# Last norm: accumulator sums moved to GpSimd, the last product taken tile by tile

### What does this kernel compute?

```python
def hybrid_layer(h, ...):
    ...
    f = rmsnorm(h, norm_ff_w)
    return h + jnp.square(jax.nn.relu(f @ w_ff1)) @ w_ff2      # 1024 -> 4096 -> 1024

def second_block(...):
    ...
    return rmsnorm(h, final_norm_w)[:, N_META:]

def rmsnorm(x, w):
    return x * lax.rsqrt(jnp.mean(jnp.square(x), axis=-1, keepdims=True) + 1e-5) * w
```

### Which lines change?

GpSimd does the five adds of whole accumulators, each after the products that it needs are kept. VectorE keeps product 24 sooner after `hidden_lo(26)`, and product 25 after the sums into ACC 7. The four tiles of product 26 are taken between the sums of the last 512 tokens and their scalings; each tile of product 27 is followed at once by its scaling. ScalarE squares the first 512 features of the first 512 tokens when product 26 is kept, and gives their sum to `Ln` as its bias. The semaphore `sv_zero` counts GpSimd's adds.

```diff
@@ -810,6 +810,7 @@
         G0, K0, WH0 = 4 * L8 + CREDIT + 4, L8 + 2, L8 + 1
         HH0, HL0, SUM0 = 8, 16, NPROJ + NHID
         LASTF = NPROJ + NHID - 1
+        SUMMED0 = 7
         R11, R12, R22, R21 = range(4)
         R_IN = ((w_loaded[0], 8 * L8 + 16), (w_loaded[1], 8 * L8), (pw_loaded[0], 16 * (LASTF // 2) + 16),
                 (pw_loaded[1], 16 * ((LASTF - 1) // 2) + 16), (x_in[3], 32))
@@ -1183,6 +1184,13 @@
                     pool.wait_ge(head_scaled, HSUM0 + 4 * b + v + 1)
                     store_form(b, name, src)
 
+            def gather(d, s):
+                pool.tensor_tensor(ACC[d], ACC[d], ACC[s], ALU.add).then_inc(sv_zero, 1)
+
+            def kept_product(g):
+                for t in range(4):
+                    pool.wait_ge(kept[t], K0 + g + 1)
+
             def residual(dst, th, nh, s):
                 pool.dma_start(dst, x2_d.rearrange("(t p) d -> p t d", p=P)[:, 4 * th:4 * th + 4, nh * HALF:(nh + 1) * HALF]).then_inc(s, 16)
 
@@ -1194,6 +1202,15 @@
             residual(ACC[3], 0, 1, xb_in[1])
             pool.wait_ge(w_lo, WH0 + 7 * 2 + R_USED[R21])
             residual(QUARTER[1][:, :, :], 1, 1, meta_in)
+            kept_product(21)
+            gather(2, 1)
+            kept_product(22)
+            gather(3, 5)
+            kept_product(23)
+            gather(6, 1)
+            pool.drain()
+            gather(7, 6)
+            gather(3, 6)
 
         @block.scalar
         def _(act):
@@ -1820,11 +1837,20 @@
                 if g < 26:
                     weight_hi(g + 2)
             for v, t in enumerate(LAST_ROWS):
-                st = stats[:, t:t + 1]
+                st, first = stats[:, t:t + 1], stats[:, 32 + t:33 + t]
+                if v == 4:
+                    for u in range(4):
+                        act.wait_ge(kept[u], K0 + 27)
+                        act.activation(YQ[:, 0:HALF], Y[u][:, 0:HALF], ACT.Square, accum_out=stats[:, 32 + u:33 + u])
+                        act.drain()
+                        act.activation(stats[:, 32 + u:33 + u], stats[:, 32 + u:33 + u], ACT.Identity, scale=1.0 / DM, bias=1e-5)
                 act.wait_ge(y_ready, v + 1)
-                act.activation(YQ[:, :], Y[t][:, :], ACT.Square, accum_out=st)
+                if v < 4:
+                    act.activation(YQ[:, :], Y[t][:, :], ACT.Square, accum_out=st)
+                else:
+                    act.activation(YQ[:, HALF:DM], Y[t][:, HALF:DM], ACT.Square, accum_out=st)
                 act.drain()
-                act.activation(st, st, ACT.Ln, scale=1.0 / DM, bias=1e-5)
+                act.activation(st, st, ACT.Ln, scale=1.0 / DM, bias=1e-5 if v < 4 else first)
                 act.drain()
                 act.activation(st, st, ACT.Exp, scale=-0.5).then_inc(fin_rstd, 1)
 
@@ -2602,71 +2628,69 @@
             dve.wait_ge(*v_kept(LASTF))
             with_product(LASTF, 3, 6, out_ap(LASTF, 3)).then_inc(by_dve, 1)
 
-            def keep_product(g):
+            def keep_tile(g, t):
                 c, o = divmod(g, 7)
                 p_ = PRODUCT_OF[o]
-                if c == 0 and p_ in (2, 3, 4):
-                    dve.wait_ge(*{2: (xb_in[0], 144), 3: (xb_in[1], 144), 4: (late_gain, 48)}[p_])
+                a, b = ACC[p_][:, t, :], bank[4 * ((g + 1) % 2) + t]
+                dve.wait_ge(gp_done, G0 + 4 * g + t + 1)
+                if g >= 26:
+                    h = slice((g - 26) * HALF, (g - 25) * HALF)
+                    last = dve.tensor_tensor(Y[t][:, h], b, a, ALU.add)
+                elif p_ == 4:
+                    last = dve.tensor_tensor(a, a, b, ALU.subtract)
+                elif c == 0 and p_ in (1, 5, 6, 7):
+                    last = dve.tensor_copy(a, b)
+                else:
+                    last = dve.tensor_tensor(a, b, a, ALU.add)
+                last.then_inc(*((y_ready, 1) if g == 27 else (kept[t], 1)))
+
+            def keep_product(g):
+                if g in (1, 2, 3, 4, 5, 6):
+                    p_ = PRODUCT_OF[g]
+                    if p_ in (2, 3, 4):
+                        dve.wait_ge(*{2: (xb_in[0], 144), 3: (xb_in[1], 144), 4: (late_gain, 48)}[p_])
                 for t in range(4):
-                    a, b = ACC[p_][:, t, :], bank[4 * ((g + 1) % 2) + t]
-                    dve.wait_ge(gp_done, G0 + 4 * g + t + 1)
-                    if g >= 26:
-                        h = slice((g - 26) * HALF, (g - 25) * HALF)
-                        last = dve.tensor_tensor(Y[t][:, h], b, a, ALU.add)
-                    elif p_ == 4:
-                        last = dve.tensor_tensor(a, a, b, ALU.subtract)
-                    elif c == 0 and p_ in (1, 5, 6, 7):
-                        last = dve.tensor_copy(a, b)
-                    else:
-                        last = dve.tensor_tensor(a, b, a, ALU.add)
-                    if g == 27:
-                        last.then_inc(y_ready, 1)
-                        if t:
-                            final_scale(3 + t)
-                    else:
-                        last.then_inc(kept[t], 1)
+                    keep_tile(g, t)
 
             def final_scale(v):
                 t = LAST_ROWS[v]
                 dve.wait_ge(fin_rstd, v + 1)
                 dve.scalar_tensor_tensor(Y[t][:, :], Y[t][:, :], stats[:, t:t + 1], GF[:, :], ALU.mult, ALU.mult).then_inc(fin_ok, 1)
 
-            def gather(d, s):
-                dve.tensor_tensor(ACC[d], ACC[d], ACC[s], ALU.add)
-
-            for g in range(28):
+            for g in range(25):
                 weight_sum(g + 2)
-                if g < 27:
-                    weight_lo(g + 1)
-                    hidden_lo(g + 1)
+                weight_lo(g + 1)
+                hidden_lo(g + 1)
                 if g == 0:
                     hidden_sums(LASTF)
                 else:
                     keep_product(g - 1)
-                if g == 23:
-                    dve.drain()
-                    gather(2, 1)
-                elif g == 24:
-                    dve.wait_ge(meta_in, 32)
-                    dve.drain()
-                    gather(6, 1)
-                    gather(3, 5)
-                    dve.drain()
-                    gather(3, 6)
-                    dve.tensor_tensor(ACC[5], ACC[5], QUARTER[1][:, :, :], ALU.add)
-                elif g == 26:
-                    dve.drain()
-                    gather(7, 6)
-                    dve.drain()
-                    for t in range(4):
-                        dve.tensor_tensor(Y[4 + t][:, 0:HALF], ACC[4][:, t, :], ACC[7][:, t, :], ALU.add)
-                        dve.tensor_tensor(Y[4 + t][:, HALF:DM], ACC[5][:, t, :], ACC[7][:, t, :], ALU.add).then_inc(y_ready, 1)
-                elif g == 27:
-                    dve.wait_ge(own_gain, 32)
-                    for v in range(4):
-                        final_scale(v)
-            keep_product(27)
-            final_scale(7)
+            weight_lo(26)
+            hidden_lo(26)
+            keep_product(24)
+            dve.wait_ge(meta_in, 32)
+            dve.wait_ge(sv_zero, SUMMED0 + 2)
+            dve.tensor_tensor(ACC[5], ACC[5], QUARTER[1][:, :, :], ALU.add)
+            weight_lo(27)
+            hidden_lo(27)
+            dve.wait_ge(sv_zero, SUMMED0 + 4)
+            keep_product(25)
+            dve.drain()
+            for t in range(4):
+                dve.tensor_tensor(Y[4 + t][:, 0:HALF], ACC[4][:, t, :], ACC[7][:, t, :], ALU.add)
+                dve.tensor_tensor(Y[4 + t][:, HALF:DM], ACC[5][:, t, :], ACC[7][:, t, :], ALU.add).then_inc(y_ready, 1)
+                if t == 2:
+                    keep_tile(26, 0)
+            dve.wait_ge(own_gain, 32)
+            for v in range(4):
+                final_scale(v)
+                if v < 2:
+                    keep_tile(26, v + 1)
+            keep_tile(26, 3)
+            dve.wait_ge(sv_zero, SUMMED0 + 5)
+            for t in range(4):
+                keep_tile(27, t)
+                final_scale(4 + t)
 
         @block.tensor
         def _(pe):
```

More of the change, by code:

```diff
@@ L678, in build @@
         km_ok, km_turned, km_raw, v_turned = sem("meta_keys_kept"), sem("meta_keys_turned"), sem("meta_keys_raw"), sem("values_turned")
-        sv_zero, sv_ok, extra, extra_kept = sem("zeroed"), sem("sv_kept"), sem("meta_product_done"), sem("meta_product_kept")
+        sv_zero, sv_ok, extra, extra_kept = sem("zeroed_or_products_summed"), sem("sv_kept"), sem("meta_product_done"), sem("meta_product_kept")
         s_done, s_copied, s_max, s_exp, p_ready = sem("swa_scores"), sem("swa_copied"), sem("swa_max"), sem("swa_exp"), sem("swa_probs")
```

### What does the profiler show before the change?

The page is one execution under the profiler, slowest core; times in us unless marked ns, Lnnn a source line. Parts: engine busy times, 40 slices in busy tenths (PEclk is TensorE's granted clock), DMA queues, the critical chain, the costliest instruction groups (busy, mean ns, idle before and its releaser), DMA issues.

```text
span 2502.6 us, 30784 instructions
## 1 busy us (share of the span) xinstructions
PE 2426.3 (97%) x12114; PEld 1987.3 (79%) x12114; DVE 1608.2 (64%) x2075; ACT 1102.9 (44%) x1832; POOL 212.9 (9%) x352
## 2 busy tenths in 40 slices
PE   6999999999999999999999999999999999999997
PEld 5888888888777777878888876787788888888886
DVE  7887566555666665367742655157657777678769
ACT  6665322233566665323422336234545444533333
POOL 0011111111000000100001003000001121100000
PEclk9999999999999999999999999999999999999999
DMA  4222333333231121634123410110233444674432
GB/s 139 97 102 103 101 110 105 97 110 113 98 101 59 60 84 45 236 126 185 38 99 131 135 35 18 35 35 18 85 140 113 151 150 154 234 262 144 151 134 101
DMA packets 139178, 277.52 MB, mean 111 GB/s; under 512 B 17805, under 2 KB 91210, under 8 KB 132250
## 3 DMA queue, kind: packets, MB, share of 16 engines
q1 hardware_dynamic: 109354, 175.54, 21.1%
q0 software_dynamic: 29680, 100.02, 11.2%
HBM read 195.83 MB, written 79.69 MB: 110 GB/s over the span
## 4 chain that ended last, share of the span: by engine, by line
PE 86%; DVE 6%; ACT 3%; DMA 2%; issue 1%; DVEq 1%; ACTq 1%; SPq 0%; POOL 0%
PE ps L2726 33%; PE ps L618 12%; PE ps L3382 8%; PE ps L2980 7%; PE ps L2825 6%; PE ps L2781 2%; PE ps L2799 2%; PE ps L612 2%; PE ps L3276 1%; PE ps L2810 1%; PE ps L2895 1%; PE ps L2910 1%; PE ps L2965 1%; PE ps L3261 1%; DMA hidden_raw<-hidden_forms 1%
## 5 line engine op out<-in xcount | busy, mean ns | idle before, releaser
L1936 DVE TENSOR_TENSOR proj_out<-ps,proj_out 128x512 f32<-128x512 f32 x292 | 195.1, 685 | 211.9 <-PE ps L2726 200.7
L2726 PE MATMUL ps<-a_hi,pw_hi 128*128 128x512 f32 x528 | 207.0, 392 | 0.8 <-ACT proj_out L1261 0.8
L2726 PE MATMUL ps<-a_lo,pw_hi 128*128 128x512 f32 x528 | 205.6, 389 | 0.0
L2726 PE MATMUL ps<-t_hi,pw_hi 128*128 128x512 f32 x464 | 182.2, 393 | 0.0
L2726 PE MATMUL ps<-t_lo,pw_hi 128*128 128x512 f32 x464 | 180.6, 389 | 0.0
L2726 PE MATMUL ps<-a_hi,pw_lo 128*128 128x512 f32 x352 | 137.2, 390 | 0.0
L598 DVE TENSOR_TENSOR w_lo<-w_raw,w_hi 128x2048 fp32r<-128x2048 f32 x27 | 61.8, 2288 | 87.7 <-ACT w_hi L594 82.6
L2726 PEld LDWEIGHTS ps<-a_hi,pw_hi 128*128 128x128 f32 x528 | 99.1, 188 | 21.2 <-issue 1.2
L2726 PEld LDWEIGHTS ps<-a_lo,pw_hi 128*128 128x128 f32 x528 | 99.2, 188 | 20.2
L2021 DVE TENSOR_TENSOR_SCAN c<-l,r 128x128 f32<-128x128 f32 (+7 forms) x64 | 86.7, 1355 | 41.3 <-ACT l L1383 36.7
L1875 DVE TENSOR_TENSOR pw_lo<-pw_raw,pw_hi 128x512 fp32r<-128x512 f32 x176 | 113.0, 683 | 0.1
(11 more groups left out here) (513 smaller groups left out, 6564.5 us busy)
## 6 DMA issues: line engine op xcount, KB each, us to landing
pw_raw<-in_w_in SPq DMA_DIRECT2D x30, 1024.0 KB, 5.3
hidden_raw<-hidden_forms SPq DMA_DIRECT2D x28, 1024.0 KB, 4.8
projections<-proj_out POOLq DMA_DIRECT2D x88, 256.0 KB, 3.0
w_raw<-in_w_in SPq DMA_DIRECT2D x17, 1024.0 KB, 5.2
pw_raw<-in_w_ff SPq DMA_DIRECT2D x16, 1024.0 KB, 6.2
w_quarter<-in_w_ff SPq DMA_DIRECT2D x16, 1024.0 KB, 7.4
hidden_forms<-proj_out POOLq DMA_DIRECT2D x56, 256.0 KB, 3.3
hidden_forms<-nb POOLq DMA_DIRECT2D x56, 256.0 KB, 3.4
```

Of the source, the lines that this page charges most:

```text
L1936: return dve.tensor_tensor(out_ap(n, j), product_bank(n, o), src, ALU.add)
L2726: last = pe.matmul(product_bank(n, o), w, a[:, k0 + k, t], start=(k == 0 and g == 0), stop=(k == 3 and g == 2))
```

### What were the times without the change?

| what | value |
|---|---|
| time, median of 3 runs | 2508.1 us (2507.78 to 2509.45) |
| the profiled execution's own time | 2504.36 us |
| its span in the profile | 2502.6 us |
| busy: TensorE, VectorE, ScalarE, GpSimd | 97%, 64%, 44%, 9% of the span |
| 2440 to 2450 us: busy TensorE, VectorE, ScalarE, GpSimd | 10.00, 9.91, 3.84, 0.00 us |
| 2460 to 2470 us | 10.00, 10.00, 1.92, 0.00 us |
| 2480 to 2490 us | 9.16, 10.00, 5.24, 0.00 us |
| 2490 to 2503 us | 0.00, 7.51, 6.11, 0.00 us |

### What was predicted before the run?

VectorE was taken to bound the end until, relieved of 11 us of adds, it waits for TensorE; four rounds from 2481.0 then end 4.8 to 6 us earlier. Taking 5.2 off 2508.1 gave 2502.9 us, range 2501.2 to 2505.6.

### What happened to the run time?

New time over old: 1.0039, so close to no change.

The changed kernel takes 2517.98 us (median of 7 runs, 2513.74 to 2520.68) against 2508.42 us before (median of 7, 2505.97 to 2509.92): 9.6 us more, a ratio of 1.0039 with a 95% interval of 1.0029 to 1.0048. The forecast was 2502.9 us.

A forecast was written before the change was run, and what follows sets the result against it.

The forecast's parts named there:

- VectorE sets the end: Last stage before the change: VectorE has no pause from 2440 us and takes the last product at 2490.02, behind TensorE.
- its lag of 9 us: VectorE's delay behind TensorE at the last product: first tile ready near 2481.0, first kept at 2490.02.
- VectorE should wait for TensorE: Before the last product: losing 11 us of adds, VectorE finishes earlier work near 2480 and takes the first tile at 2481.0.
- GpSimd's adds: Five accumulator adds, begun as products 21 to 23 are kept: 5.1 us each, ending near 2466, just in time.
- The last rounds: Last product's four tiles, each added, squared, made a scale and scaled: 3.1 to 3.4 us each, from 2481.0 to 2493.5-2494.7.
- The way to a slower kernel: GpSimd's adds take twice as long beside VectorE, product 25's sum lands near 2474, time about 2510.3 us; chance of slower 0.06.

### Why was the prediction wrong?

The forecast was 2502.9 us, 5.2 us less than before; the kernel took 2517.98 us against 2508.42 us. "The last stage" below runs from the start of VectorE's weight sum for product 25, with which the round that prepares product 24 begins, to the end of the last scaling. The main cause of the measured slowdown is that GpSimd's adds and those VectorE instructions that read both operands from SBUF exclude each other. Five VectorE instructions of 2048 columns (four subtractions and an add) that take 2.28 us alone took 5.35, 6.70, 6.70, 4.31 and 6.68 us in the changed kernel: 18.3 us of waiting, more than the 11.0 us that the five adds had cost VectorE. With the adds back on VectorE and nothing else undone the kernel took 2511.15 us; with GpSimd filling the accumulators with zeros instead of adding, as long and with the same semaphores, 2502.8 us.

The Trainium skill, page "SBUF — State Buffer", section "Who interferes with whom", says that a VectorE instruction with two SBUF inputs contends with a GpSimd instruction that reads SBUF, not with one that only writes it, and that the one that comes second waits for the whole of the first. The runs agree on each point: 6.70 us beside an add, 2.28 us beside a fill. Four VectorE instructions with one operand in PSUM took 2.47 us, alone or beside an add.

Point by point:

- "VectorE sets the end" was right. It is late for TensorE before the change (first tile of the last product taken at 2490.02, ready near 2481.0) and stayed so after (taken 62.1 us into the last stage instead of 55.5).
- "The change takes five adds [...], 11 us, from VectorE. That is more than its lag of 9 us, so VectorE should wait for TensorE": this step failed. It priced the adds on GpSimd by their length and left every other VectorE instruction at its length alone. The step would have held without the exclusion: with fills in place of adds VectorE did wait for TensorE, 0.80 us. In the changed kernel the balance is 18.3 - 11.0 = 7.3 us more on VectorE by the rows, and the last product was taken 6.6 us later in the stage; the difference is the four `drain` instructions that had kept VectorE's adds apart, 0.16 to 0.18 us each before, which went with them.
- GpSimd's adds were estimated at 5.1 us each from an operation of 512 columns (1.265 us). An add that nothing held up took 4.60 us; three of the other four took 6.50 to 6.64, because GpSimd too waits for VectorE. The last ended at 2482.65, not near 2466 (43.3 us into the last stage, not 31.5). The Trainium skill, page "GPSIMD Engine Reference", section "Elementwise — side-by-side cycle accounting", gives 4.497 us for a float32 add of 2048 columns; the 4.60 us measured here agrees within 3%.
- The last rounds were forecast at 3.1 to 3.4 us and took 3.31 (2503.88 to 2507.19 from scaling to scaling). The size was right. What the sum took for granted is that they start at 2481.0, where TensorE's own pace of 2.72 us a tile sets the floor. In the changed kernel TensorE's last matmul began at 2500.11 and VectorE took the first tile at 2501.49: all four tiles lay ready, the turn was pure loss, and the rounds took 13.6 us instead of the 9.4 of before. With the order of before put back, and the adds still on GpSimd, the four rounds took 8.8 us and the kernel 2514.42 us.
- The way to a slower kernel that the forecast named, adds that take twice as long beside VectorE so that a sum comes late, had the right pair of engines and the wrong price. The adds took 1.4 times as long as the undisturbed one; 16.3 of the 18.3 us of waiting fell on VectorE's own preparation of the last products. That also held up TensorE, which stood idle for 4.3 us before its last product, but its tiles were not what VectorE waited for.

The sum as measured: 6.6 us from the exclusion, net of the adds that VectorE no longer does, and 4.2 us from the rounds (13.6 against 9.4), together the 10.8 us by which the last stage grew; the medians differ by 9.6 us.

### What carries over to other kernels?

Work that moves from VectorE to GpSimd is only off VectorE if the two can run side by side: a VectorE instruction with two operands in SBUF and a GpSimd add that reads SBUF cannot, so a 2.2 us add became a 4.6 us hold. Look for GpSimd work that only writes, or put its reads beside VectorE instructions that take one operand from PSUM, and look at what VectorE does in that very stretch before the sum is made. An order in strict turn (add, square, scale, then the next add) leaves an engine idle while another works on its tile. For an engine that is late, as VectorE was here, work on the next tile belongs in the gaps: without it the last four rounds took 13.6 us, with it 9.4. Which order is better where VectorE waits for TensorE, no run here compares.

### What did the runs show of the hardware?

- Exclusion is by whole instruction and goes both ways: VectorE's instruction ended 2.15 or 2.16 us after GpSimd's add in all five cases, and GpSimd's adds grew from 4.60 to 6.50 us when they met a VectorE instruction under way.
- Short instructions shorten each wait but delay the sum. With GpSimd's adds cut into pieces of 512 columns no wait of a VectorE instruction exceeded 1.1 us, and they came to 9.7 us in place of 18.3. But four pieces took up to 11.22 us in alternation against 5.46 us where VectorE was mostly idle, and VectorE stood idle for 4.92 us until a sum was there. The time was 2514.86 us, against 2517.98 us with whole adds.
- Such a wait is not marked as one. The waiting instruction's row is merely long, and VectorE counts as busy: the windows of the changed kernel give it 10.00 busy us of every 10 from 2450 to 2480 and 9.91 in the next ten, though 4.42 + 4.42 + 2.03 + 4.40 = 15.3 us between 2453 and 2483 were waiting. The columns are the stretch, its length, and the busy us (and instructions) of TensorE, its weight loads, VectorE, ScalarE and GpSimd, the granted clock, the DMA share and GB/s.

```profile
2450.00:2460.00 10.00, 10.00 (x46) 8.28 (x45) 10.00 (x5) 3.84 (x2) 6.50 (x1) 1.00 0.29 105
2460.00:2470.00 10.00, 10.00 (x45) 8.00 (x44) 10.00 (x7) 3.84 (x2) 6.50 (x1) 1.00 0.31 105
2470.00:2480.00 10.00, 9.95 (x45) 7.95 (x44) 10.00 (x7) 0.00 (x0) 8.99 (x2) 1.00 0.01 2
2480.00:2490.00 10.00, 5.70 (x22) 4.32 (x21) 9.91 (x7) 0.00 (x0) 2.65 (x1) 0.89 0.00 0
```
